# Down stage of a gated conv-FFN in a mixed order of blocks, with ScalarE's Silu for the gate

## The diff under test

The order in which the down stage's half chunks are used becomes B11, B21, plain block 0 (two halves), B22, T1, plain block 1 (two halves), T3, T2, T4. The seven products now make blocks 2 and 3, and blocks 0 and 1 are plain. The products are given other PSUM banks: plain block 0 goes to `acc[1]`, B22, T1, plain block 1, T2 and T4 to `tps`, T3 to `acc[0]`. VectorE's sequence of splits, differences and additions is rewritten to match. The gate's activation was `tanh(x/2)` on ScalarE and a VectorE product `(t + 1) * x`, with the factor 0.5 in the product with up; it becomes `Silu` on ScalarE and a plain product with up. The running sums are in two tensors, `corner_3` and `corner_4`, and `fold` acts before blocks 2 and 3. The loads of the next unit wait for the last use of their slot in the new order (`LAST_LO`).

The core of the diff:

```diff
+        FORM_B11, FORM_B21, PLAIN_0, _, FORM_B22, FORM_T1, PLAIN_1, _, FORM_T3, FORM_T2, FORM_T4 = range(
+            DOWN, DOWN + N_BLK + CORNERS)
...
                     act.wait_ge(conv_done, UNITS * l + u + 1)
-                    copy(gate_f[:, :, :], conv[:, :, :], ACT.Tanh, scale=0.5).then_inc(tanh_done, 1)
+                    copy(gate_f[:, :, :], conv[:, :, :], ACT.Silu).then_inc(silu_done, 1)
...
-                def silu(u):
-                    dve.wait_ge(tanh_done, UNITS * l + u + 1)
-                    dve.scalar_tensor_tensor(conv[:, :, :], gate_f[:, :, :], 1.0, conv[:, :, :], ALU.add,
-                                             ALU.mult).then_inc(silu_done, 1)
...
-                    dve.scalar_tensor_tensor(conv[:, :, :], up_f[:, :, :], 0.5, conv[:, :, :], ALU.mult,
-                                             ALU.mult).then_inc(g_done, 1)
+                    dve.tensor_tensor(conv[:, :, :], up_f[:, :, :], gate_f[:, :, :], ALU.mult).then_inc(g_done, 1)
...
                     tap_0(u)
+                    go(13, 15)
+                    go(15, 16)
                     t_sum(w, i, 1, corner(i, 0, 0), corner(i, 1, 0), corner(i, 0, 0))
-                    go(13, 15)
+                    go(16, 17)
                     t_sum(w, i, 2, corner(i, 1, 0), corner(i, 1, 1), corner(i, 1, 0))
-                    silu(u)
+                    gated(u)
+                    go(17, 18)
                     t_sum(w, i, 3, corner(i, 1, 1), corner(i, 1, 1), corner(i, 0, 0))
-                    go(15, 16)
+                    go(18, 20)
+                    dve.wait_ge(corners_zero, 2 * l + 2)
+                    product_added(FORM_B11, sum_p1, acc[0][:, 0, :], None, acc_free[0])
+                    product_added(FORM_B21, h_block(0, 2), acc[0][:, 1, :], 0, acc_free[0])
                     t_sum(w, i, 4, corner(i, 0, 1), corner(i, 0, 1), corner(i, 1, 1))
-                    go(16, 17)
-                    gated(u)
-                    go(17, 19)
-                    dve.wait_ge(corners_zero, l + 1)
-                    product_added(FORM_B11, corner_sum[:, 0], acc[0][:, 0, :], None, acc_free[0])
-                    product_added(FORM_B21, h_block(0, 0), acc[0][:, 1, :], 0, acc_free[0])
-                    go(19, 21)
-                    product_added(FORM_B22, h_block(0, 1), acc[1][:, 0, :], 0, acc_free[1])
-                    product_added(FORM_T1, corner_sum[:, 1], acc[1][:, 1, :], None, acc_free[1], 3)
-                    go(21, 22)
-                    product_added(FORM_T3, corner_sum[:, 2], tps[:, 0, :], None, t_done)
-                    product_added(FORM_T2, corner_sum[:, 3], tps[:, 1, :], None, t_done)
-                    go(22, 23)
-                    product_added(FORM_T4, h_block(1, 0), tps[:, 2, :], 1, t_done)
-                    go(23, 25)
-                    for t in range(TT):
-                        product_added(PLAIN + 1, h_block(t, 2), acc[0][:, t, :], t, acc_free[0])
-                    go(25, 27)
-                    for t in range(TT):
-                        product_added(PLAIN + 3, h_block(t, 3), tps[:, (3 + t) % T_BANKS, :], t, t_done, 1 if t == 0 else 4)
+                    go(20, 22)
+                    product_added(PLAIN_0 + 1, h_block(0, 0), acc[1][:, 0, :], 0, acc_free[1])
+                    product_added(PLAIN_0 + 1, h_block(1, 0), acc[1][:, 1, :], 1, acc_free[1], 3)
+                    go(22, 24)
+                    product_added(FORM_B22, h_block(0, 3), tps[:, 0, :], 0, t_done)
+                    product_added(FORM_T1, sum_p5, tps[:, 1, :], None, t_done)
+                    go(24, 26)
+                    product_added(PLAIN_1 + 1, h_block(0, 1), tps[:, 2, :], 0, t_done)
+                    product_added(PLAIN_1 + 1, h_block(1, 1), tps[:, 3, :], 1, t_done)
+                    product_added(FORM_T3, sum_p7, acc[0][:, 0, :], None, acc_free[0], 2)
+                    go(26, 27)
+                    product_added(FORM_T2, sum_p6, tps[:, 0, :], None, t_done)
+                    product_added(FORM_T4, h_block(1, 2), tps[:, 1, :], 1, t_done, 3)
...
                 def fold(l, j):
-                    if j >= 2:
+                    if j < 2:
                         return
...
                     corner_product(m0 + FORM_B11, w, a11, acc[0][:, 0, :])
                     corner_product(m0 + FORM_B21, w, a12, acc[0][:, 1, :])
+                    for _ in down(m0 + PLAIN_0, b0 + 3, gt, w):
+                        pass
                     pe.wait_ge(s_split_lo, (UNITS - 1) * l + u)
-                    free_acc(l, b0 + 3, w)
-                    corner_product(m0 + FORM_B22, w, s4, acc[1][:, 0, :])
-                    corner_product(m0 + FORM_T1, w, s1, acc[1][:, 1, :])
-                    for n, a in ((0, s3), (1, s2), (2, a22)):
-                        corner_product(m0 + FORM_T3 + n, w, a, new_job(l, j0 + 4 + n, w))
-                    for _ in down(m0 + PLAIN, b0 + 4, gt, w):
+                    corner_product(m0 + FORM_B22, w, s4, new_job(l, j0 + 4, w))
+                    corner_product(m0 + FORM_T1, w, s1, new_job(l, j0 + 5, w))
+                    for _ in down(m0 + PLAIN_1, None, gt, w, j0 + 6):
                         pass
-                    for _ in down(m0 + PLAIN + 2, None, gt, w, j0 + 7):
-                        pass
+                    free_acc(l, b0 + 4, w)
+                    corner_product(m0 + FORM_T3, w, s3, acc[0][:, 0, :])
+                    corner_product(m0 + FORM_T2, w, s2, new_job(l, j0 + 8, w))
+                    corner_product(m0 + FORM_T4, w, a22, new_job(l, j0 + 9, w))
```

More of the change, by code:

```diff
@@ L210, in build @@
         xa = (x_both[:, :, 0, :], x_both[:, :, 1, :])
-        with ExitStack() as early:
-            sb("below_corners", [P, KT // 2, S], scope=early)
-            corner_sum = sb("corner_sum", [P, 4, BLK], scope=early)
         xb = (sb("xb_hi", [P, KT, S], F32R), sb("xb_lo", [P, KT, S], F32R))
@@ L219, in build @@
         mask = sb("mask", [P, 2 * P])
+        with ExitStack() as early:
+            corner_3 = sb("corner_3", [P, 3, BLK], scope=early)
         win = sb("win", [P, 2, 2, PAD + S])
@@ L271, in build @@
             rstd_row = sb("rstd_row", [P, S], scope=scope)
-            sb("below_p", [P, 3, S], scope=scope)
+            corner_4 = sb("corner_4", [P, BLK], scope=scope)
+            sb("below_p", [P, S], scope=scope)
             gt = (sb("gt_hi", [P, 4, S], F32R, scope=scope), sb("gt_lo", [P, 4, S], F32R, scope=scope))
@@ L350, in build @@
         conv_done = sem("conv_done")
-        tanh_done = sem("tanh_done")
         g_done = sem("g_done")
@@ L369, in build @@
         t_made = sem("t_made")
+        sum_p1, sum_p7, sum_p6, sum_p5 = corner_3[:, 0], corner_3[:, 1], corner_3[:, 2], corner_4[:, :]
         LAT_Q, LAT_KV = 0, LKT
@@ L399, in chunk_of @@
             return m // 2 if m < M_DOWN else (m - EXTRA) // 2
[L401 to L404, removed]
+        DOWN = 4 * (KT // 4)
+        FORM_B11, FORM_B21, PLAIN_0, _, FORM_B22, FORM_T1, PLAIN_1, _, FORM_T3, FORM_T2, FORM_T4 = range(
+            DOWN, DOWN + N_BLK + CORNERS)
+        IN_RAW = {PLAIN_0: (0, 0), PLAIN_0 + 1: (0, 1), PLAIN_1: (1, 0), PLAIN_1 + 1: (1, 1),
+                  FORM_B11: (2, 0), FORM_B21: (2, 1), FORM_B22: (3, 1), FORM_T1: (2, 0), FORM_T3: (3, 0),
+                  FORM_T2: (3, 1), FORM_T4: (2, 1)}
+        T_ORDER = (FORM_T1, FORM_T3, FORM_T2, FORM_T4)
+        LAST_LO = (PLAIN_0 + 1, PLAIN_1 + 1, FORM_T4, FORM_T4)
         def raw_half(n):
-            down = 2 * (KT // 4)
             if n >= UNIT_HALVES:
                 return UNIT_CHUNKS + (n - UNIT_HALVES) // 2, n - UNIT_HALVES & 1
[L411 to L414, removed]
+            if n >= DOWN:
+                return 2 * (KT // 4) + IN_RAW[n][0], IN_RAW[n][1]
             return n // 2, n & 1
@@ L440, in load @@
                 m = 2 * c + 2 + (0 if c < CH["ple"] - N_BLK else EXTRA)
-                if 0 <= c - (CH["ple"] - N_BLK) < 2:
-                    m = 2 * RAW_SLOTS + M_DOWN - UNIT_HALVES + FORM_T4 + 1
+                if 0 <= c - (CH["ple"] - N_BLK) < N_BLK:
+                    m = 2 * RAW_SLOTS + M_DOWN - UNIT_HALVES + LAST_LO[c - (CH["ple"] - N_BLK)] + 1
                 sp.wait_ge(lo_done, HALVES * l + m)
@@ L539, in load_at @@
                     first = M_UNIT + i * UNIT_HALVES + 2 * RAW_SLOTS
-                    freed = (-(UNIT_HALVES - 1 - FORM_T4),) * 2 + (-2, 0) if n < RAW_SLOTS else [2 * (n - RAW_SLOTS) + 2]
-                    sp.wait_ge(lo_done, HALVES * l + LOOP_HALVES * w + first + freed[n if n < RAW_SLOTS else 0])
+                    if n < RAW_SLOTS:
+                        freed = max(LAST_LO[n] + 1 - UNIT_HALVES, 2 * (n + 1) - 2 * RAW_SLOTS)
+                    else:
+                        freed = 2 * (n - RAW_SLOTS) + 2
+                    sp.wait_ge(lo_done, HALVES * l + LOOP_HALVES * w + (first + freed))
                     sp.sem_inc(slot_seen, 1)
@@ L658, in _ @@
                     p_landed, 16)
```

(34 more changed lines are left out.)

## What the kernel has to compute

```python
def conv_gated_ffn(x, w_up, conv_w, conv_b, w_down):
    gu = x @ w_up
    gate, up = gu[..., :D_FF], gu[..., D_FF:]
    gate = causal_depthwise_conv(gate, conv_w, conv_b)     # three taps
    return (jax.nn.silu(gate) * up) @ w_down

for i in range(DEPTH):                                     # DEPTH = 2
    ...                                                    # token mixer
    h = h + conv_gated_ffn(rms_norm(h, norm_ffn_g[i]), w_up[i], conv_w[i], conv_b[i], w_down[i])
    gate = jax.nn.sigmoid(rms_norm(h, norm_ple_g[i]) @ w_ple_gate[i])
    h = h + (p[i] @ w_ple[i]) * gate
```

## Baseline

| | before |
|---|---|
| time, median of 3 runs | 2183.87 us |
| profiled execution: its time / its span | 2181.74 us / 2179.9 us |
| TensorE matmul busy | 2149.6 us (99%) |
| TensorE weight load busy | 1858.8 us (85%) |
| VectorE busy | 1730.0 us (79%) |
| ScalarE busy | 1119.1 us (51%) |
| GpSimd busy | 48.9 us (2%) |
| granted TensorE clock, mean | 0.998 |
| mean HBM traffic | 186 GB/s |

### Its profile

How to read it: one execution, slowest core, us unless ns; L and a number is a source line. 1 busy time by engine, 2 the same in 40 slices (tenths; PEclk the granted TensorE clock), 3 DMA queues, 4 the chain that set the end, 5 groups by cost and what they waited for, 6 DMA issues and landing times.

```text
span 2179.9 us, 32733 instructions
## 1 busy us (share of the span) xinstructions
PE 2149.6 (99%) x11526; PEld 1858.8 (85%) x11526; DVE 1730.0 (79%) x2213; ACT 1119.1 (51%) x1419; POOL 48.9 (2%) x112
## 2 busy tenths in 40 slices
PE   9999999999999999999999999999999999999998
PEld 8898888888888888878898988888888888888786
DVE  6797569888889888896557975789888889888964
ACT  6555545544455544545554654455554555554554
POOL 2000000000000000000000000000000000000011
PEclk9999999999999999999999999999999999999999
DMA  7745555446655446645556455555546655446462
GB/s 265 213 136 175 187 196 199 170 154 217 213 195 198 170 154 224 212 174 188 176 185 175 136 192 170 203 194 189 178 154 230 212 193 193 168 159 231 174 213 97
DMA packets 233323, 406.75 MB, mean 187 GB/s; under 512 B 14828, under 2 KB 50268, under 8 KB 233096
## 3 DMA queue, kind: packets, MB, share of 16 engines
q1 hardware_dynamic: 231976, 402.72, 54.8%
q0 software_dynamic: 512, 1.76, 0.2%
q10 hardware_dynamic: 736, 1.07, 0.1%
HBM read 403.42 MB, written 2.10 MB: 186 GB/s over the span
## 4 chain that ended last, share of the span: by engine, by line
PE 92%; DVE 4%; issue 3%; ACT 0%; DVEq 0%; POOL 0%; POOLq 0%; ACTq 0%
PE acc L2078 16%; PE tps L2078 16%; PE acc L1897 12%; PE acc L1899 12%; PE acc L1898 11%; PE tps L2088 8%; PE acc L2088 8%; DVE w_lo L1551 2%; PE tps L1898 2%; PE tps L1899 2%; PE tps L1897 2%; PE tps L1954 1%; PE acc L1984 1%; DVE h L1521 1%; DVE corner_sum L1680 1%
## 5 line engine op out<-in xcount | busy, mean ns | idle before, releaser
L989 ACT ACTIVATE w_hi<-raw 128x1024 fp32r<-128x1024 f32 x540 | 556.8, 1057 | 554.7 <-PE acc L2088 116.6
L1551 DVE TENSOR_TENSOR w_lo<-raw,w_hi 128x1024 fp32r<-128x1024 f32 x540 | 649.4, 1224 | 158.0 <-ACT w_hi L989 145.5
L1175 DVE TENSOR_TENSOR w_lo<-raw,w_hi 128x1024 fp32r<-128x1024 f32 (+1 forms) x288 | 342.4, 1211 | 144.4 <-ACT w_hi L715 138.7
L715 ACT ACTIVATE w_hi<-raw 128x1024 fp32r<-128x1024 f32 (+2 forms) x287 | 290.2, 1043 | 179.3 <-PE acc L1899 127.0
L2078 PE MATMUL acc<-xa,w_hi 128*128 128x512 f32 x1536 | 366.1, 391 | 0.0
L2078 PE MATMUL tps<-xa,w_hi 128*128 128x512 f32 x1536 | 361.2, 390 | 0.0
L2078 PEld LDWEIGHTS tps<-xa,w_hi 128*128 128x128 f32 x1536 | 285.5, 188 | 57.1
L2078 PEld LDWEIGHTS acc<-xa,w_hi 128*128 128x128 f32 x1536 | 283.9, 188 | 56.0 <-DVE h L1513 0.4
L1898 PE MATMUL acc<-w_hi,xb_lo 128*128 128x512 f32 x640 | 249.3, 390 | 0.0
L1897 PE MATMUL acc<-w_hi,xb_hi 128*128 128x512 f32 x560 | 220.8, 394 | 0.0
L1899 PE MATMUL acc<-w_lo,xb_hi 128*128 128x512 f32 x560 | 218.4, 390 | 0.0
(11 more groups left out here) (263 smaller groups left out, 2676.3 us busy)
## 6 DMA issues: line engine op xcount, KB each, us to landing
raw<-in_w_up SPq DMA_DIRECT2D x176, 1024.0 KB, 5.0
raw<-in_w_down SPq DMA_DIRECT2D x88, 1024.0 KB, 5.0
raw<-in_w_out SPq DMA_DIRECT2D x32, 1024.0 KB, 5.0
raw<-in_w_ple_gate SPq DMA_DIRECT2D x32, 1024.0 KB, 5.0
raw<-in_w_in SPq DMA_DIRECT2D x21, 1024.0 KB, 5.4
raw<-in_w_ukv SPq DMA_DIRECT2D x8, 1024.0 KB, 5.6
raw<-in_w_in SPq DMA_DIRECT2D x8, 864.0 KB, 4.8
raw<-in_w_uq SPq DMA_DIRECT2D x6, 1024.0 KB, 5.6
```

The lines of the kernel that those rows point to most:

```text
L715: copy(w_hi[:, half_of(m), 0:n], raw[:, c % RAW_SLOTS, at:at + n], ACT.Copy).then_inc(hi_done, 1)
L989: copy(w_hi[:, half_of(m), :], raw[:, c % RAW_SLOTS, half * HALF:(half + 1) * HALF], ACT.Copy).then_inc(hi_done, 1)
L1175: dve.tensor_tensor(w_lo[:, half_of(m), 0:n], raw[:, c % RAW_SLOTS, at:at + n], w_hi[:, half_of(m), 0:n].bitcast(F32), ALU.subtract).then_ ...
L1551: dve.tensor_tensor(w_lo[:, half_of(m), :], raw[:, slot, half * HALF:(half + 1) * HALF], w_hi[:, half_of(m), :].bitcast(F32), ALU.subtract ...
```

## Timing with the edit

Run time went up by 1.6%.

The changed kernel takes 2217.39 us (median of four runs, 2216.99 to 2219.24) against 2182.72 us before (2181.55 to 2183.98): 1.016 times as long, 95% interval 1.0143 to 1.0178, or 34.7 us more. The profiled execution took 2219.24 us, its span is 2217.5 us.

The account below looks back on a forecast made before the run. TensorE was taken to bound the kernel; a new wait at each unit's end outweighs the one removed by 1.3 to 1.5 us, times 20, about 28 us slower, with perhaps 2 us back from the fold: 2210 us, range 2190 to 2220.

Parts of the forecast that it names:

- the one wait that the change can take away: In each of 20 units, TensorE waits 0.46 us for the first plain half's `w_lo`; 10 to 14 us in all.
- VectorE's row from the split of B22's half to T3's addition: Down stage: 15 large operations and nine additions, about 23 us from 675.26, so T3's addition ends at 698.2.
- TensorE's 90 matmuls of the down stage: Down stage: 90 x 0.229 = 20.6 us without a stall, from 675.81 to about 696.4.
- TensorE stands 1.9 us or more at the unit's end: Next unit's first gate matmul waits for `acc[0]`, freed by T3's addition; 1.3 to 1.5 us more, times 20, about 28 us.
- The Silu removes a VectorE product: Gate activation: a 1.2 us VectorE product goes, already counted in VectorE's queue.
- ScalarE has room for its table loads: Gate activation on ScalarE: the Silu's table loads fit in; no time was put on them.
- The later fold: At the layers' ends, folding later may give back about 2 us.

## Looking back

### Why the prediction was right, and the term it had wrong

The main cause is the place of one addition in VectorE's new program. The next unit's gate needs the PSUM bank that T3's product leaves, and VectorE adds T3 behind two splits and two other additions, 4 us after TensorE has finished it. TensorE stands 2.0 us for it at each of the 18 passages from unit to unit. With that addition moved ahead, and nothing else changed, the kernel took 2184.1 us in place of 2217.4 us.

The forecast of 2210 us, in a range of 2190 to 2220, named this wait; the measured 2217.4 us lies near the upper end of the range. Point by point:

- *TensorE bounds the kernel, and the one wait that the change can take away is 0.5 to 0.7 us a unit.* Nearly right. A unit without any such wait takes 64.85 us (with the Silu alone), with it 65.60 us: 0.75 us.
- *VectorE's row from the split of B22's half to T3's addition takes about 23 us and starts when ScalarE's rounding is done.* Right: 616.55 to 639.66 us in the trace after, 23.1 us, from 15 large operations 1.135 us apart and nine smaller ones. The rows of the large ones say 1.22 us; the distance of the starts is what adds up. The Trainium skill, on the page "Perfetto Trace Analysis", section "Optimizing Scalar/DVE Operations", says that a part of an instruction's profiled latency overlaps the next instruction. The trace agrees, with 1.22 us against 1.135 us.
- *TensorE's 90 matmuls of the down stage take 20.6 us without a stall.* Not quite. The pace of 0.229 us was taken from a stretch that begins with a slow restart; the matmuls from B11 to T3 start 0.227 us apart, which gives 20.4 us. And a stall was overlooked: T2 goes to the bank that B22's addition frees, and that addition ended at 634.88 us, when T2 could have begun at 634.76. This break of 0.37 us adds nothing to the changed kernel as it stands. In all 18 passages the gate starts 0.05 to 0.06 us after T3's addition ends, and VectorE gets there without waiting for T2; an earlier T2 would only make TensorE wait longer at the gate. That is read from the trace: no kernel was run with B22's addition moved and T3's left in its place. The break costs time once T3's addition is out of the way: with the additions of B22 and T1 moved ahead too, 6.6 us came off (2184.1 to 2177.5 us).
- *TensorE stands 1.9 us or more at the unit's end in place of 0.5 to 0.7, so 1.3 to 1.5 us more, 20 times, 28 us.* Right in kind, a little small. With both waits out the new order's unit takes 64.86 us, the same as the old order's with the Silu alone; the changed kernel's takes 67.23 us. So 2.4 us are lost in place of 0.75 us: the break of 0.37 us and the 2.0 us at the gate. That is 1.63 us more, at 18 passages and not 20: 29.4 us.
- *The Silu removes a VectorE product and ScalarE has room for it.* Right. In the old order the Silu alone brought 12.8 us (2182.2 to 2169.4 us). In the new order taking it back cost 21.5 us (2217.4 to 2238.9 us), near the 22.7 us of 20 operations of 1.135 us. The new order added 48.0 us to the old order with the Silu. So the change, taken in this order, is a gain of 12.8 us and a loss of 48.0 us in one.
- *ScalarE has room for its table loads.* Right for two of three. The trace after has three more loads than before, 1283 ns each. Two stand in idle time of ScalarE while it waits for the convolution, once a layer. The third comes right before the exponential of layer 1's first softmax, and TensorE then waits 0.9 us for that softmax; this wait is in the trace with the Silu alone too, and in neither of the two kernels with tanh. The Trainium skill, "ScalarE: Activation LUTs", section "What ACT_TABLE_LOAD costs", gives the same 1283 ns and a drain of about 1380 ns beside it. The trace agrees on the load and shows no drain: the third load starts 0.01 us after the end of the activation before it, and the exponential 1.30 us after the load's start.
- *The later fold may give back about 2 us at the layers' ends.* This is the step that failed. The waits around the fold were 9.8 us before and are 9.7 us in the three other kernels with the new order, so the later fold gave back next to nothing. (In the trace after they are 8.2 us: TensorE ran at the slower clock just ahead of one of them, which is 1.1 us there and 2.55 us in the other layer.) The rest of what happens at the layers' ends was put at nothing, and it costs time. Outside the 18 passages the kernel lost 5.3 us (34.7 less 29.4) instead of gaining 2: 7.3 us, about what the forecast was short by (7.4 us). The 1.4 us that the units took over the 28 forecast were nearly offset by the median before, which was 2182.7 us where the forecast started from 2183.9.

What makes up the layers' ends was read from the two profiled executions and not tried by an experiment. These lie further apart than the medians: 37.5 us, 8.1 us more than the units' 29.4. The last unit of a layer loses 0.37 us ahead of T2 and then 2.2 us waiting for GpSimd's rounding remainder of the last gate, in place of 0.75 us: 3.6 us in two layers. The softmax waits 0.9 us. TensorE's granted clock falls to its lower level in four stretches of some 3 us around the layers' ends (from 976, 1010, 2079 and 2102 us on, at 0.50), against one before (from 2060 us on), the last microseconds of the execution left aside; a stretch costs up to 1.7 us (below), so about 5 us. The shorter waits around the fold take back 1.6 us. This adds up to about 8 us. The same terms fit the 8 us by which the new order with both waits out (2177.5 us) still lags the Silu alone (2169.4 us) at the same time of a unit: there TensorE waits 5.9 us for GpSimd in all, and has three slow stretches against two.

### What to carry to other kernels

When TensorE bounds a kernel and another engine empties its banks, write down for each bank the product that last used it, the position of its emptying in the other engine's program, and the matmul that wants it next; here the reorder that saved a wait in the middle of a stage left the stage's last bank with the longest queue ahead. Adding the start-to-start distances of the operations in that queue from one fixed event gave the length of the queue within 0.1 us. It has to be done for every bank that is used again: a smaller wait hid ahead of the large one, and was worth 6.6 us only after the large one was gone. The ends of the loops need a sum of their own; here they cost 5.3 us where a gain of 2 us had been put. A change of two parts should be timed in its parts: here a gain of 12.8 us was hidden by a loss nearly four times as large.

### What was not expected of the hardware

At the end of layer 0 TensorE stood 2.0 us, and after it the granted clock fell to 0.5, its lower level of 1.2 GHz, for three microseconds: matmuls started 0.43 us apart where they had started 0.227 us apart. The timeline of TensorE in the kernel after, and the window (us; busy of TensorE, weight load, VectorE, ScalarE and GpSimd; granted clock; DMA share; GB/s):

```profile
976.19 0.56 PE L1894 MATMUL acc<-w_hi,xa 128*128 128x512 f32 x1 [2.00 <-POOL xa L667]
976.54 0.63 PE L1895 MATMUL acc<-w_hi,xa 128*128 128x512 f32 x1
976.97 0.63 PE L1896 MATMUL acc<-w_lo,xa 128*128 128x512 f32 x1
...
979.93 0.40 PE L1894 MATMUL acc<-w_hi,xa 128*128 128x512 f32 x1
```

```profile
976.50:979.50 3.00, 3.00 (x8) 2.34 (x7) 3.00 (x4) 0.00 (x0) 0.00 (x0) 0.50 1.01 378
```

The nine starts from 976.19 to 979.93 take 3.74 us; at 0.227 us they would have taken 2.04 us, so 1.7 us are lost. At the end of layer 1 there was a wait of 2.0 us too, and from about 1.5 us after it the granted clock was again 0.50 for three microseconds. Between the units TensorE stood 1.7 us; the granted clock stayed at 1.00, and the first 16 matmuls after it took only 0.13 us more than without a wait.

The length of the stop alone does not decide. In the kernel before, TensorE stands 2.62 us at the same place of both layers:

```profile
979.95 1.09 PE L1954 MATMUL tps<-ident,h 128*128 128x128 f32 x8 [2.62 <-DVEq L1518]
2060.64 1.97 PE L1954 MATMUL tps<-ident,h 128*128 128x128 f32 x8 [2.62 <-DVEq L1518]
```

Behind the first the granted clock stays at 1.00, behind the second it is 0.5, and the same eight matmuls take 1.97 us in place of 1.09. In the new order with tanh the two waits of 2.0 us for GpSimd had no slow stretch behind them. So a stop of the same size can cost nothing behind it or as much again.
